# Probabilities transposed through a float32r view of the same memory, in a two-layer encoder on one core

## The chip, the core and the metric

The kernel runs on 1 core of one Trainium2 chip. The metric is the device time of one execution in microseconds (us), lower is better. The engines are TensorE (PE; its weight loads are listed apart, as PEld), VectorE (DVE), ScalarE (ACT), GpSimd (POOL) and SyncE (SP), which issues every DMA. Data is float32. "Rounded" below is float32r: four bytes as well, but an operand of this type passes TensorE in one matmul instruction, where a float32 matmul becomes two.

## What is computed

Two layers of an encoder on one sequence of 1024 tokens and 1024 channels, then a last RMSNorm. The part that the change is about is the softmax attention of three groups of heads, cut here to its core:

```
h = rmsnorm(x, norm_attn[l]); z = h @ w_in[l]        # split into q, k, v of three groups
A: 8 heads, 2 key/value heads, 64 wide:  p = softmax(q k / 8);          o = p @ v
B: 4 heads, 96 wide:                     p = softmax(q k / sqrt(96));   o = p @ v
C: 4 heads, two maps, 32 wide:           p_i = softmax(q_i k_i / sqrt(32) - slope * |i - j|)
                                         o = rmsnorm((p_0 - lam * p_1) @ v) * (1 - lam_init)
x = x + concat(o_a, o_b, o_c) @ w_out[l]
h = rmsnorm(x, norm_ffn[l])
x = x + (silu(conv3(h @ w_up)[gate]) * conv3(h @ w_up)[value]) @ w_down[l]
```

## The kernel before, in words

The program is written out by hand, one instruction list for each engine, with semaphores between them. The residual stream is kept transposed in `xT` (channels in partitions). To keep float32 accuracy with rounded operands, most products are made of three: each operand is split into a high part (rounded, by ACT) and a low part (what is left, by DVE or POOL), and `three` (L1552) multiplies high by high, low by high and high by low.

A layer has three phases. Phase 1 projects the input through 15 tiles (`project`, L1561) and stores q, k and v to DRAM. Phase 3 is the output projection and the gated MLP (`up`, L1780, and `down`, L1823), a dense stream of rounded matmuls. Phase 2, between them, is attention, and the change lies there.

Phase 2 goes through 32 units a layer: first 8 of group B, then 8 of C, then 16 of A. A unit is one head and one half (512) of the queries. Its probabilities stand in `prob[:, b, m, :]`: four blocks of 128 queries (m), queries in partitions, 1024 keys along the row, written by ACT's Exp (L929). For the product with v the keys must be in partitions, so every unit runs 8 steps s, one for each block of 128 keys. A step (`pe_unit`, L1714):

1. in some steps one block of scores of the next unit (`score_item`, L1640): 4 rounded matmuls for A, 6 for B, 2 for C;
2. four transposes of `prob` (L1730), 128 by 128 each, into one PSUM bank (4 or 5 in turn);
3. ACT copies the bank into `pth` (L991, rounded) and, in A and B, DVE makes the low part `ptl` (L1365); in C, ACT copies it as float32 into `ptf`;
4. the product with v of the step three before (`value_product`, L1683): in A and B two rounded matmuls (L1696, L1697), in C one float32 matmul, which is two instructions (L1692).

Once a unit, in step 6, four float32 transposes of the reciprocal sums follow (L1743). DVE takes the row maximum of every block of scores (L1260; with the ALiBi term in C, L1257) and, in C, mixes the two maps (L1329; one of four blocks on POOL, L712 and L714). Two PSUM banks for the transposes, two pairs for scores and four slots of `pth` keep the engines a step or two apart.

`pe.transpose(out, in_, ident)` loads the data tile as the weights and passes the identity through: one weight load and one matmul instruction in transpose mode.

Before the first layer, a start phase loads x in 8 tiles, transposes it on PE (L1536), copies it to `xT` (DVE L1148, ACT L826), makes the gained high and low parts (ACT L824, DVE L1155), squares x on ACT (L831) and takes a root (L833) and a reciprocal (DVE L1164). Then all engines meet at a fence (`meet`, L257). PE runs the first projection tile before it waits at that fence; behind it stand the transposes of the reciprocal root (L1601).

Of the kernel before, what the change touches and what calls it, by code (L numbers as in the profile page):

```python
# [17 lines left out]
F32R = mybir.dt.float32r  # L18
F16 = mybir.dt.float16
ALU = mybir.AluOpType  # L20
ACT = mybir.ActivationFunctionType
AX = mybir.AxisListType

P = 128
# [106 lines left out]
def build(nc, x_in, first_gain, w_in, w_uq, w_ukv, w_out, w_up, w_down, vecs, consts, dist, rope_a, rope_b, out):  # L131
# [12 lines left out]
    with ctx:  # L144
        def sb(stack, name, shape, dt=F32):
            return stack.enter_context(nc.sbuf_tensor(name, shape, dt))


        vec, cst = sb(ctx, "vec", [P, VW]), sb(ctx, "cst", [P, CW])
        gain0 = sb(ctx, "gain0", [P, KT])  # L150
        small = sb(ctx, "small", [P, 10])
        xsum, xroot, xinv = (sb(ctx, n, [P, TT]) for n in ("xsum", "xroot", "xinv"))
        yroot, yinv = sb(ctx, "yroot", [P, TT]), sb(ctx, "yinv", [P, TT])
# [7 lines left out]


        ph13 = ExitStack()
        xT, rstd = sb(ph13, "xT", [P, KT, T]), sb(ph13, "rstd", [P, T])

        ph1 = ExitStack()
# [33 lines left out]
        vfull0 = sb(ph2, "vfull0", [P, TT, P])  # L200
        prob1b = sb(ph2, "prob1b", [P, 2, T])
        vfull = [vfull0, sb(ph2, "vfull1", [P, TT, P])]
        prob = sb(ph2, "prob", [P, 2, 4, T])
        vst = [sb(ph2, "vst0", [P, TT, P], F32R), vst1]
        nmx = sb(ph2, "nmx", [P, 2, 8])
# [7 lines left out]
        def sem(name):  # L213
            return ctx.enter_context(nc.semaphore(name))
# [2 lines left out]
        settled = {n: sem("settled_" + n) for n in ("PE", "DVE", "Activation", "Pool", "SP")}  # L217
        const_loaded, vec_loaded = sem("const_loaded"), sem("vec_loaded")
        dve_step = sem("dve_step")

        xt_done, xt_copied, x_root, x_inverted = sem("xt_done"), sem("xt_copied"), sem("x_root"), sem("x_inverted")
        x_in_full = [sem(f"x_in_full{m}") for m in range(TT)]
# [569 lines left out]
        def _(act):  # L792
# [23 lines left out]
                    act.activation(wslot(w0h, it % 2), w, ACT.Copy).then_inc(w_hi, 1)  # L816

            act.wait_ge(const_loaded, 32)
            for t in range(KT):
                if t < KT // 2:  # L820
                    act.wait_ge(x_final, t + 1)
                else:
                    act.wait_ge(xt_done, t + 1)
                act.activation(two(xgh[:, t, :]), first_banks(t), ACT.Identity, scale=gain0[:, t:t + 1]).then_inc(xg_hi, 1)  # L824
                if t >= KT // 2:
                    act.activation(two(xT[:, t, :]), first_banks(t), ACT.Copy).then_inc(xt_copied, 1)  # L826
                if t < 2:
                    hi_item(0, t, wait=False)
# [302 lines left out]
        def _(dve):  # L1131
# [30 lines left out]
                first_lo(t)  # L1162
            dve.wait_ge(x_root, 1)
            dve.reciprocal(xinv[:, :], xroot[:, :]).then_inc(x_inverted, 1)  # L1164
            dve.sem_inc(x_final, KT // 2)
            meet(dve, 0, 0)

# [364 lines left out]
        @block.tensor  # L1532
        def _(pe):
            pe.wait_ge(const_loaded, 32)
            def first_transpose(t, m):
                return pe.transpose(ps[:, 2 * (t % 4) + m // 4, m % 4 * P:(m % 4 + 1) * P], stage[m][:, t * P:(t + 1) * P], ident)  # L1536

# [21 lines left out]
            for l in range(L):  # L1559
# [80 lines left out]
                def score_item(x, i):  # L1640
                    it, st, b = x["item0"] + i, stack[x["par"]], x["half"]
                    if i == 0 and x["half"] == 0:
                        g = x["group"]
                        pe.wait_ge(stack_full[x["par"]], (l * LOADED[0] + LOADED0[g] + LOADS[g] + x["pair"] * LOADS[g]) * 16)
                    if x["k"] == 0 and i < 2:
                        pe.wait_ge(z_ready, l * NT + NT - 1 + i)
                    pe.wait_ge(exp_done, l * NS + it - 1 + EXP_CREDIT)
                    qt = i // 2 if x["group"] == "C" else i
                    c0 = b * HALF + qt * P
                    if x["group"] == "A":  # L1650
                        rows, terms = P, ((0, 1), (0, 2))
                    elif x["group"] == "B":
                        rows, terms = 96, ((0, 2), (1, 2), (0, 3))
                    else:
                        rows, terms = P, ((2 * (i % 2), 2 * (i % 2) + 1),)
                    for n, (q, k) in enumerate(terms):
                        for kh in range(2):
                            ins = pe.matmul(score_banks(i)[:, kh, :], st[q][0:rows, c0:c0 + P], st[k][0:rows, kh * HALF:(kh + 1) * HALF],  # L1658
                                            start=n == 0, stop=n == len(terms) - 1)
                    ins.then_inc(scores_done, 1)  # L1660

                for t in range(NT):
                    project(t)
                    if t == NT - 1:
                        score_item(unit(0), 0)
                    if t == 0:
                        pe.wait_ge(fence, l * 5 + 5)
                    if t == 1:
                        squares_sum(job_no("scq", 0), 0, ones, sq[:, :], True, False).then_inc(sq_free, 1)
                    for kind, a in JOBS.get(t, []):  # L1670
                        job(kind, a)
# [42 lines left out]
                def pe_unit(x, prev, nx, after):  # L1714
                    b = x["half"]
                    for s in range(8):
# [10 lines left out]

                        transposed_free(x, prev, s)
                        for m in range(4):
                            ins = pe.transpose(ps[:, 4 + s % 2, m * P:(m + 1) * P], prob[:, b, m, s * P:(s + 1) * P], ident)  # L1730
                        ins.then_inc(trans_done, 1)
                        if s >= LAG:
                            value_product(x, s - LAG)
# [233 lines left out]
```

## Time and profile before

| | us |
|---|---|
| median of 3 runs | 2973.75 |
| range of the 3 runs | 2973.37 to 2975.53 |
| profiled execution, its own time | 2976.88 |
| its span | 2975.0 |
| PE busy in the span | 2885.8 (97%) |
| DVE busy | 1996.5 (67%) |
| ACT busy | 1319.3 (44%) |
| POOL busy | 462.1 (16%) |
| units of phase 2, layer 1 | 255.5 to 680.1 |
| units of phase 2, layer 2 | 1716.7 to 2141.2 |

The span is the profile's length of the execution, from its first to its last instruction; 1.9 us of the execution's time lie outside it. "Busy" counts an instruction from start to end; matmuls overlap one another, so that the pace of a stream is read from the starts in the timeline and not from the mean duration. The two phase-2 stretches are given from the first to the last unit's L1743 transposes.

### The profile page before, as it was taken

Reading aid. Unit: us, or ns where it says so; the run is one execution under the profiler, and the core shown is the slowest. Engines: PE = TensorE matmul, PEld = TensorE weight load, DVE = VectorE, ACT = ScalarE, POOL = GpSimd, SP = SyncE. Lnnn points to the kernel's source line nnn. Section 1 sums busy time; section 2 is a strip of 40 time slices with the busy share of each in tenths; the row PEclk is TensorE's granted clock in tenths of the full one; section 3 lists DMA queues with packets and bytes.
Section 4 is the critical chain, followed back from the end, with each engine's and each line's share of the span. In section 5 each row is a group of like instructions: output and inputs, shape, how many; then the busy total and the mean of one; then the engine's idle time right before and its main releaser. Section 6 shows DMA issues by size and latency. Waiting matters only on the chain.

```text
span 2975.0 us, 36854 instructions
## 1 busy us (share of the span) xinstructions
PE 2885.8 (97%) x13552; PEld 2308.7 (78%) x13552; DVE 1996.5 (67%) x2316; ACT 1319.3 (44%) x1843; POOL 462.1 (16%) x243
## 2 busy tenths in 40 slices
PE   7999889999999999999999998899999999999998
PEld 5777656888888888888877785578888888888887
DVE  3987887992465555556678878889716565565555
ACT  4326888993322212221333387889824222212223
POOL 1211332223300000000131123322341000000002
PEclk9999999999999999999999999999999999999999
DMA  5455333432112111111135643234312111112102
GB/s 198 152 170 127 79 82 67 88 78 97 43 60 68 43 42 57 42 42 42 41 133 195 171 98 72 64 86 95 110 43 71 43 56 43 42 42 59 54 29 57
DMA packets 236532, 236.67 MB, mean 80 GB/s; under 512 B 59520, under 2 KB 199680, under 8 KB 236416
## 3 DMA queue, kind: packets, MB, share of 16 engines
q1 hardware_dynamic: 236416, 235.13, 27.9%
q8 instruction: 72, 1.18, 0.2%
q14 instruction: 44, 0.36, 0.0%
HBM read 184.24 MB, written 50.86 MB: 79 GB/s over the span
## 4 chain that ended last, share of the span: by engine, by line
PE 82%; DVE 10%; issue 4%; ACT 3%; DMA 1%; SPq 0%; POOL 0%; ACTq 0%; DVEq 0%
PE ps L1819 31%; PE ps L1834 16%; PE ps L1556 11%; PE ps L1658 8%; PE ps L1730 6%; PE ps L1696 3%; PE ps L1697 3%; DVE ps L1257 2%; PE ps L1692 2%; PE ps L1799 1%; DVE r L1242 1%; PE ps L1743 1%; DVE prob L1329 1%; PE ps L1587 1%; DVE r L1285 0%
## 5 line engine op out<-in xcount | busy, mean ns | idle before, releaser
L1658 PE MATMUL ps<-stack 128*128 128x512 f32 (+1 forms) x1152 | 344.6, 416 | 44.7 <-ACT prob L929 19.1
L1455 DVE TENSOR_TENSOR xT<-ps,xT 128x512 f32<-128x512 f32 x352 | 241.4, 690 | 210.3 <-PE ps L1834 210.0
L1658 PEld LDWEIGHTS ps<-stack 128*128 128x128 f32 (+1 forms) x1152 | 204.8, 189 | 155.7 <-ACT prob L929 51.7
L1730 PEld LDWEIGHTS ps<-cst,prob 128*128 128x128 f32 x2048 | 254.1, 142 | 88.9 <-issue 19.5
L1730 PE MATMUL ps<-cst,prob 128*128 128x128 f32 x2048 | 310.1, 274 | 7.7 <-issue 4.0
L929 ACT ACTIVATE prob<-ps,nmx 128x1024 f32<-128x1024 f32 x256 | 284.6, 1112 | 22.8 <-PE ps L1730 12.3
L1365 DVE TENSOR_TENSOR ptl<-ps,pth 128x512 fp32r<-128x512 f32 x384 | 259.1, 685 | 48.9 <-ACT pth L991 42.1
L1420 DVE SCALAR_TENSOR_TENSOR cv<-u,vec,cv 128x1024 f32<-128x1024 f32 x176 | 225.8, 1283 | 89.0 <-ACT cv L1070 78.7
L1082 ACT ACTIVATE ah<-cv 128x1024 fp32r<-128x1024 f32 x44 | 46.7, 1061 | 528.9 <-DVE cv L1433 528.9
L1819 PE MATMUL ps<-xgh,w0h 128*128 128x512 f32 x704 | 274.9, 390 | 0.0
L1819 PE MATMUL ps<-xgl,w0h 128*128 128x512 f32 x704 | 274.0, 389 | 0.0
L1819 PE MATMUL ps<-xgh,w0l 128*128 128x512 f32 x704 | 274.0, 389 | 0.0
L1260 DVE TENSOR_REDUCE nmx<-ps 128x1 f32<-128x1024 f32 x192 | 233.8, 1218 | 57.7 <-PE ps L1658 56.2
L1070 ACT ACTIVATE cv<-u,vec 128x1024 f32<-128x1024 f32 x88 | 109.6, 1246 | 349.4 <-DVE u L1414 348.6
L991 ACT ACTIVATE pth<-ps 128x512 fp32r<-128x512 f32 x384 | 228.9, 596 | 67.9 <-PE ps L1730 58.9
L1834 PE MATMUL ps<-ah,dnh 128*128 128x512 f32 x640 | 249.2, 389 | 0.0
L1834 PE MATMUL ps<-al,dnh 128*128 128x512 f32 x640 | 249.1, 389 | 0.0
L1834 PE MATMUL ps<-ah,dnl 128*128 128x512 f32 x640 | 249.1, 389 | 0.0
L1819 PE MATMUL ps<-xgl,w1h 128*128 128x512 f32 x640 | 249.1, 389 | 0.0
L1819 PE MATMUL ps<-xgh,w1h 128*128 128x512 f32 x640 | 249.1, 389 | 0.0
L1819 PE MATMUL ps<-xgh,w1l 128*128 128x512 f32 x640 | 249.1, 389 | 0.0
L1414 DVE TENSOR_TENSOR u<-ps,rstd 128x512 f32<-128x512 f32 x176 | 118.4, 687 | 189.8 <-PE ps L1819 189.7
(252 smaller groups left out, 5558.1 us busy)
## 6 DMA issues: line engine op xcount, KB each, us to landing
wraw<-in_w_up SPq DMA_DIRECT2D x88, 512.0 KB, 5.0
draw<-in_w_down SPq DMA_DIRECT2D x22, 1024.0 KB, 4.9
stack<-ka_d SPq DMA_DIRECT2D x64, 256.0 KB, 5.6
wraw<-in_w_in SPq DMA_DIRECT2D x30, 512.0 KB, 4.3
vst<-v_d SPq DMA_DIRECT2D x48, 256.0 KB, 3.8
x_d<-xT SPq DMA_DIRECT2D x2, 4096.0 KB, 17.4
wraw<-in_w_out SPq DMA_DIRECT2D x16, 512.0 KB, 5.2
stack<-qc_d SPq DMA_DIRECT2D x64, 128.0 KB, 3.5
```

Of the source, the lines that this page charges most:

```text
L929: act.activation(two(dst), score_banks(i), ACT.Exp, bias=nmx[:, b, i:i + 1], scale=scale, accum_out=rsum[:, b, i:i + 1]).then_inc(exp_done, 1)
L991: act.activation((ptf if x["group"] == "C" else pth)[:, s % NPT, :], ps[:, 4 + s % 2, :], ACT.Copy).then_inc(pt_hi, 1)
L1260: dve.tensor_reduce(nmx[:, b, i:i + 1], src, AX.XY, ALU.max, negate=True).then_inc(max_done, 1)
L1365: dve.tensor_tensor(ptl[:, s % NPT, :], ps[:, 4 + s % 2, :], pth[:, s % NPT, :].bitcast(F32), ALU.subtract).then_inc(pt_lo, 1)
L1414: ins = dve.tensor_tensor(u[:, c, 1 + b * HALF:1 + (b + 1) * HALF], ps[:, base + 2 * c + b, :], rstd[:, b * HALF:(b + 1) * HALF], ALU.mult)
L1420: return dve.scalar_tensor_tensor(cv[:, c, :], u[:, c, k:k + T], vec[:, bass.ds(f + (V_CONV + 2 * k * FT + c * FT), 1)], cv[:, c, :], ALU. ...
L1455: ins = dve.tensor_tensor(xs, ps[:, 4 + j % 4, :], xs, ALU.add)
L1556: ins = pe.matmul(outs[b], a, x_[:, b * HALF:(b + 1) * HALF], start=start and n == 0, stop=stop and n == 2)
L1658: ins = pe.matmul(score_banks(i)[:, kh, :], st[q][0:rows, c0:c0 + P], st[k][0:rows, kh * HALF:(kh + 1) * HALF], start=n == 0, stop=n == le ...
L1730: ins = pe.transpose(ps[:, 4 + s % 2, m * P:(m + 1) * P], prob[:, b, m, s * P:(s + 1) * P], ident)
L1819: ins = pe.matmul(ps[:, base + 2 * c + b, :], a[:, o:o + P], x_[:, k, b * HALF:(b + 1) * HALF], start=k == 0 and n == 0, stop=k == KT - 1 ...
L1834: ins = pe.matmul(ps[:, 4 + j % 4, :], a[:, f, t * P:(t + 1) * P], x_[:, slot + f, b * HALF:(b + 1) * HALF], start=n == 0, stop=n == 5)
```

## The change

The four transposes of `prob` in each step read the same bytes through a second tensor, `prob_r`, of type float32r, with a rounded identity `ident_r` and the output bank seen as float32r. `prob_r` is laid over `prob` by allocating it on a stack that is closed again before `prob` is allocated; `prob` itself is still written as float32. The other transposes (L1536, L1601, L1636, L1711, L1743, L1860) stay as they are.

`ident_r` is made at the start by an ACT copy, and PE's first instruction waits for it. A test is added in the start phase: after the first projection tile PE transposes one 128 by 128 block of `xT` twice into bank 6, once as float32 and once through the rounded view; DVE subtracts the two, multiplies the difference by 1e12 and adds it to that block of `xT`. The four DVE instructions stand between the reciprocal L1164 and the fence, each waits for the one before, and the first waits for PE.

```diff
+        ident_r = sb(ctx, "ident_r", [P, P], F32R)
...
+        same13 = ExitStack()
+        xT_r = sb(same13, "xT_r", [P, KT, T], F32R)
+        same13.close()
         xT, rstd = sb(ph13, "xT", [P, KT, T]), sb(ph13, "rstd", [P, T])
...
+        same = ExitStack()
+        prob_r = sb(same, "prob_r", [P, 2, 4, T], F32R)
+        same.close()
         prob = sb(ph2, "prob", [P, 2, 4, T])
...
             act.wait_ge(const_loaded, 32)
+            act.activation(ident_r[:, :], ident, ACT.Copy).then_inc(ident_rounded, 1)
...
             dve.reciprocal(xinv[:, :], xroot[:, :]).then_inc(x_inverted, 1)
+            dve.wait_ge(twice_transposed, 1)
+            step(dve.tensor_copy(r[:, 0:P], ps[:, 6, 0:P]))
+            step(dve.tensor_tensor(r[:, 0:P], ps[:, 6, P:2 * P], r[:, 0:P], ALU.subtract))
+            step(dve.tensor_scalar(r[:, 0:P], r[:, 0:P], 1.0e12, None, ALU.mult))
+            step(dve.tensor_tensor(xT[:, 0, 0:P], xT[:, 0, 0:P], r[:, 0:P], ALU.add))
             dve.sem_inc(x_final, KT // 2)
             meet(dve, 0, 0)
...
             pe.wait_ge(const_loaded, 32)
+            pe.wait_ge(ident_rounded, 1)
...
+                    if t == 0 and l == 0:
+                        pe.wait_ge(xt_copied, KT // 2)
+                        pe.wait_ge(xg_lo, KT)
+                        pe.transpose(ps[:, 6, 0:P], xT[:, 0, 0:P], ident)
+                        pe.transpose(ps[:, 6, P:2 * P].bitcast(F32R), xT_r[:, 0, 0:P], ident_r[:, :]).then_inc(twice_transposed, 1)
                     if t == 0:
                         pe.wait_ge(fence, l * 5 + 5)
...
-                            ins = pe.transpose(ps[:, 4 + s % 2, m * P:(m + 1) * P], prob[:, b, m, s * P:(s + 1) * P], ident)
+                            ins = pe.transpose(ps[:, 4 + s % 2, m * P:(m + 1) * P].bitcast(F32R), prob_r[:, b, m, s * P:(s + 1) * P], ident_r[:, :])
```

On PE the number and order of the instructions in a unit stay as they were. In the start phase two lists change. The first is ACT's at the start of the program (`xgh` and `w0h` are high parts, `wraw` the weights as loaded). Before:

```order
L824 ACT_TABLE_LOAD [waits x_final]
L824 ACTIVATE xgh<-ps,gain 128x1024 [waits const_loaded]
L816 ACTIVATE w0h<-wraw 128x1024 [waits wraw_full0]
L824 ACTIVATE xgh<-ps,gain 128x1024 [waits x_final]
L816 ACTIVATE w0h<-wraw 128x1024 [waits wraw_full1]
```

And with the change:

```order
L827 ACT_TABLE_LOAD
L827 ACTIVATE ident_r<-cst 128x128 [waits const_loaded]
L833 ACTIVATE xgh<-ps,gain 128x1024 [waits x_final]
L824 ACTIVATE w0h<-wraw 128x1024 [waits wraw_full0]
L833 ACTIVATE xgh<-ps,gain 128x1024 [waits x_final]
L824 ACTIVATE w0h<-wraw 128x1024 [waits wraw_full1]
```

The function table was loaded only when the first transposed tile had been copied (`x_final`); now its load stands first and waits for nothing, since the copy of the identity is ACT's first activation.

The second is DVE's, at the end of the start phase (`r` is a scratch tile, `z` and `e` hold the first projection tiles). Before:

```order
L1155 SCALAR_TENSOR_TENSOR xgl<-ps,gain,xgh 128x1024 [waits xt_copied] x4
L1164 RECIPROCAL xinv<-xroot 128x8 [waits x_root]
L1192 TENSOR_TENSOR z<-ps,rstd 128x512 [waits fence,job_free,proj_done,r_free]
L1192 TENSOR_TENSOR z<-ps,rstd 128x512
L1182 TENSOR_TENSOR z<-ps,rstd 64x1024 [waits proj_done,z_ready]
```

And with the change:

```order
L1164 SCALAR_TENSOR_TENSOR xgl<-ps,gain,xgh 128x1024 [waits xt_copied] x4
L1173 RECIPROCAL xinv<-xroot 128x8 [waits x_root]
L1175 COPY r<-ps 128x128 [waits twice_transposed]
L1176 TENSOR_TENSOR r<-ps,r 128x128 [waits dve_step]
L1177 TENSOR_SCALAR r<-r 128x128 [waits dve_step]
L1178 TENSOR_TENSOR xT<-xT,r 128x128 [waits dve_step]
L1206 TENSOR_TENSOR z<-ps,rstd 128x512 [waits dve_step,fence,job_free,proj_done,r_free]
```

The four instructions of the test stand ahead of DVE's arrival at the fence.

## Rows read from the trace of the kernel before

**Rows 1.** The page, busy time of PE in the whole span.
```profile
PE 2885.8 (97%) x13552; PEld 2308.7 (78%) x13552; DVE 1996.5 (67%) x2316; ACT 1319.3 (44%) x1843; POOL 462.1 (16%) x243
```

**Rows 2.** Windows: 4 units of B, 4 of C, 10 of A; columns PE, PEld, DVE, ACT, POOL busy, clock.
```profile
269.17:322.02 52.85, 52.85 (x306) 44.23 (x304) 43.00 (x57) 43.22 (x77) 10.26 (x8) 1.00 0.40 90
373.98:444.75 70.77, 62.61 (x274) 36.27 (x273) 63.32 (x119) 58.43 (x105) 25.91 (x12) 1.00 0.31 74
518.85:632.25 113.40, 113.40 (x681) 95.14 (x680) 104.86 (x142) 106.22 (x191) 25.70 (x20) 1.00 0.43 93
```

**Rows 3.** Timeline of PE, one step of a unit of A (start, length, instructions).
```profile
502.95 0.60 PE L1730 MATMUL ps<-cst,prob 128*128 128x128 f32 x4
503.30 0.48 PE L1696 MATMUL ps<-pth,vst 128*128 128x512 f32 x1
503.62 0.39 PE L1697 MATMUL ps<-ptl,vst 128*128 128x512 f32 x1
503.85 0.60 PE L1730 MATMUL ps<-cst,prob 128*128 128x128 f32 x4
```

**Rows 4.** Timeline of the weight loads in the same step.
```profile
503.27 0.19 PEld L1696 LDWEIGHTS ps<-pth,vst 128*128 128x128 f32 x1
503.38 0.19 PEld L1697 LDWEIGHTS ps<-ptl,vst 128*128 128x128 f32 x1
```

**Rows 5.** Groups by line and shape on PE, whole span: busy, mean ns, idle before.
```profile
L1730 PE MATMUL ps<-cst,prob 128*128 128x128 f32 x2048 | 310.1, 274 | 7.7 <-issue 4.0 <-DVE ptl L1365 2.1 <-ACT prob L929 0.2
L1692 PE MATMUL ps<-ptf,vfull 128*128 128x512 f32 x256 | 131.1, 594 | 0.0
```

**Rows 6.** Timeline of PE: a float32 matmul, and rounded ones, first and fifteenth of a stream.
```profile
499.86 1.02 PE L1692 MATMUL ps<-ptf,vfull 128*128 128x512 f32 x2
...
999.63 0.39 PE L1819 MATMUL ps<-xgl,w0h 128*128 128x512 f32 x1
...
1002.80 0.39 PE L1819 MATMUL ps<-xgh,w0l 128*128 128x512 f32 x1
```

**Rows 7.** By line, weight loads: duration min/median/max in ns, first and last start.
```profile
L1730 PEld LDWEIGHTS ps<-cst,prob x2048: 137/141/369, 243.7 to 2141.9; 128*128 128x128 f32 x187
...
L1692 PEld LDWEIGHTS ps<-ptf,vfull x256: 189/191/193, 366.9 to 1962.3; 128*128 128x128 f32 x128
...
L1556 PEld LDWEIGHTS ps<-xgl,w0h x16: 187/188/188, 29.9 to 39.6; 128*128 128x128 f32 x16
...
L1536 PEld LDWEIGHTS ps<-cst,e x4: 226/228/230, 21.6 to 24.1; 128*128 128x128 f32 x4
...
L1556 PEld LDWEIGHTS ps<-xgh,w0l x2: 329/329/329, 45.4 to 45.9; 128*128 128x128 f32 x2
```

**Rows 8.** Windows: the stretch after the fence; granted clock third from the end.
```profile
43.70:47.40 3.70, 3.65 (x14) 3.20 (x15) 0.91 (x2) 2.06 (x2) 2.37 (x1) 0.57 0.74 225
```

**Rows 9.** Timeline of weight loads of float32 matmuls one column wide, first and last.
```profile
2948.17 0.30 PEld L1849 LDWEIGHTS ps<-cst,cv 128*128 128x128 f32 x2
...
2949.06 0.30 PEld L1849 LDWEIGHTS ps<-cst,cv 128*128 128x128 f32 x2
```

**Rows 10.** Timeline of ACT in a unit of C, one step.
```profile
386.95 1.11 ACT L929 ACTIVATE prob1b<-ps,nmx 128x1024 f32<-128x1024 f32 x1
...
388.06 0.59 ACT L991 ACTIVATE ptf<-ps 128x512 f32<-128x512 f32 x1
...
388.72 1.11 ACT L929 ACTIVATE prob<-ps,nmx 128x1024 f32<-128x1024 f32 x1
```

**Rows 11.** Timeline of the start phase: table load, a copy, and the fence.
```profile
17.46 1.28 ACT L824 ACT_TABLE_LOAD   x1 [17.46 <-DVE xT L1148]
...
21.11 1.21 DVE L1148 COPY xT<-ps 128x1024 f32<-128x1024 f32 x1
...
43.40 0.20 DVE L1164 RECIPROCAL xinv<-xroot 128x8 f32<-128x8 f32 x1 [8.62 <-ACT xroot L833]
...
43.75 0.51 PE L1601 MATMUL ps<-cst,xinv 128*128 128x128 f32 x3 [3.49 <-DVEq L260]
```

More of the change, by code:

```diff
@@ L219, in build @@
         dve_step = sem("dve_step")
+        ident_rounded, twice_transposed = sem("ident_rounded"), sem("twice_transposed")
         xt_done, xt_copied, x_root, x_inverted = sem("xt_done"), sem("xt_copied"), sem("x_root"), sem("x_inverted")
```

## The prediction

> **What bounds the kernel now.** I read the page first: PE is busy for 97% of the span [rows 1], so a shorter PE instruction counts wherever PE never waits. Then the windows, phase by phase of attention [rows 2]. In the four units of B (13.21 us each) and the ten of A (11.34 us each) PE's busy time equals the window: PE sets the pace. The next engine is ACT, at 43.22/4 = 10.81 us a unit in B and 106.22/10 = 10.62 in A; DVE has 10.75 and 10.49. In C (17.69 us each) PE is busy 15.65, DVE 15.83, ACT 14.61: nobody is full, and scores, maxima, exponentials and mixes wait for one another. So B can take nearly all that PE gives up, A only 11.34 - 10.62 = 0.72 us a unit, C little.
>
> Inside a step of A the timeline shows how the 0.90 us are made up [rows 3]: four transposes start at 502.95, the next four at 503.85. Three gaps between four transposes are 0.60 - 0.272 = 0.33 us, so one costs **0.110 us** (the 0.27 us of the group's row [rows 5] is its length with the drain, and they overlap). The two rounded matmuls make up the rest, 0.227 each. In the whole span PE idles only 7.7 us ahead of the 2048 transposes [rows 5].
>
> **What a transpose costs through the rounded view.** The trace shows no such transpose. Two things could set its 110 ns: passing the 128 columns of the identity, or loading the data as weights.
>
> Passing. A float32 matmul instruction over 512 columns follows its twin after 1.02 - 0.594 = 0.43 us; the rounded ones start 3.17/14 = 0.2264 us apart [rows 6]. Rounding halves the passing of one instruction. The float32 transpose's 110 ns for 128 columns is a quarter of 0.43: it passes at the float32 rate. At the rounded rate it would be 0.227/4 = 57 ns.
>
> Loading. Weight loads of float32 matmuls one column wide, where passing is nothing, start 0.89/8 = 0.111 us apart (eight loads from the first row to the last) [rows 9]. That is also 110 ns, and if a transpose's load took as long, the faster passing would be hidden behind it. But the loads of transposes are shorter: 141 ns against 188 to 191 for plain ones, rounded or not [rows 7]. With 47 ns less than the 111 of a plain one, such a load would take 64. At the lower clock level (the granted clock is 0.57 in the window after the fence [rows 8]; the transposes of 21.6 to 24.1 us are at the same spacing, twice the later one) the two last 228 and 329 ns [rows 7]: 87 more for the transpose, 141 more for the plain load. What follows the clock is smaller in the transpose's load, 87 ns at most. All of this is for float32 transposes; that the rounded one keeps the short load is the assumption on which I forecast. Bounds for one rounded transpose in a stream: 57 below, 87 above if the load is the short one, 111 if it is the plain one. I take **60**, near the lower bound, since 64 and 57 are the two readings from full clock.
>
> The Trainium skill, "TensorE: Matmul & The Clock Gate", section "LDWEIGHTS (loading the stationary operand)", gives P / 1.2 ns for P columns, 107 for 128, with no shorter case for transposes. By it the change gives nothing; that is the first rival below. Rows 9 agree with it for plain loads; the 141 against 188 of rows 7 speaks against it for transposes.
>
> Behind the fourth transpose comes the load of L1696's weights, a plain one: it starts with the last transpose (503.27) and is followed by the next load 0.11 later [rows 4]. Today the 110 ns of the last transpose hide it. Behind 60 ns, 111 - 60 = 51 stick out. A group of four so saves 4 x (110 - 60) - 51 = **149 ns**. The same page, section "Weight-path perf modes", says that fast weight load is on for 128 weights of any type but FP32; by it rounded weights would load faster and the 51 would shrink to nothing. Rows 7 show no difference, 188 rounded against 191 float32, and the sum goes by them.
>
> **The sum.** 64 units, 8 groups each, 512 groups; counts of instructions are unchanged.
> - B, 16 units: 8 x 0.149 = 1.19 us each, leaving 12.02, above ACT's 10.81. I take 14 units, since the last of each layer already prepares C: 14 x 1.19 = 16.7 us.
> - A, 32 units: PE would need 10.15, ACT has 10.62. Late next is ACT, with the copies of the transposed blocks and the exponentials. I take 0.65 of the 0.72, for 30 units (the first of each layer waits for C): 19.5 us. Bounds 0 and 0.72.
> - C, 16 units: in the part where steps follow each other evenly, ACT goes from one exponential to the next in 1.77 us, of which the exponential and a copy fill 1.11 + 0.59 = 1.70 [rows 10]. So at most 0.07 a step for some five steps, 0.35 a unit, 5.6 us. Elsewhere in the unit DVE's mixes set the pace. Bounds: 0, and 8 x 0.149 = 1.19 a unit.
> - Start, ACT: the function table's load, 1.28 us, stands in the chain from the first copied tile to the fence [rows 11]; it moves ahead of everything, into the time in which x is still on its way. Saves 1.28, since ACT's squares and root end that chain. The copy of the identity, 128 columns where a copy of 1024 takes 1.21 [rows 11], is over before x's first tile is there, and PE, which waits for it, is not held up.
> - Start, the test: PE's two transposes fit into the 3.49 us in which PE waits at the fence; without that cover they would cost 0.2. DVE's four instructions lie on the path, each waiting for the one before, and all engines wait at the fence behind them: SP with the loads of layer 1, ACT with the next high part, PE with L1601. Bounds for one: 0.20 (the reciprocal of 8 columns) and 1.21 (a copy of 1024) [rows 11]. By columns, 0.20 + (1.21 - 0.20)/8 = 0.33: 1.3 us for four, bounds 0.8 and 4.8. PE's idle time at the fence grows by that much, after which the clock is low for about 3.7 us as now. Together with the table load: 0.
>
> Sum: 16.7 + 19.5 + 5.6 = 41.8 us. The profiled execution took 2976.9, so 2935.1; the median of the runs is 3.1 lower, which gives **2932 us**, 1.4% less.
>
> **Rivals.**
> - *The load sets the pace* (no change). If the rounded transpose loads like a plain operand, it costs 111 instead of 110. For it: passing and loading both come to 110 ns today, and all rounded loads in the trace are the long kind. Against: the short load goes with the transposing, in the rows at hand. Time: 2048 x 0.001 = 2 us at most on top, nothing else, so 2974 to 2976; I take 2975. If the view changed nothing at all in how the instruction runs, the time would be the same, and so it would be if the transpose dropped low bits: that changes data, through the test even grossly, and no duration.
> - *Slower.* A rounded matmul costs a little more than its columns: 0.2264 us at full clock, where float32 passes the same 512 columns in half of 0.43 = 0.215, so 12 ns on every instruction. If this comes on top of a load of 111, for each rounded transpose, one costs 123 and a group 4 x 13 = 52 ns more. It decides from the point where load and passing together exceed 110. B 8 x 0.052 x 16 = 6.7, A 13.3, C some 2: 22 us, 2996.
> - *Half the gain.* Load of 87: a group saves 4 x 23 - 24 = 68 ns; B 7.6, A 0.54 x 30 = 16, C 3: 27 us, 2947. It belongs to the forecast's case.
> - *More than forecast.* If the load behind the group hides too, 200 ns a group: B 1.6 x 16 = 25.6, A at its cap 0.72 x 32 = 23, C up to 1.19 x 16 = 19: 68 us, 2906. The lower end.
>
> **Chances.** Forecast with its own range (2906 to 2953): 0.66. No change: 0.22. Slower: 0.12. A measurement of this kernel can tell some 0.2%, 6 us, from no change; the cases fall on one side each. The range that should hold the time 8 times in 10 runs from 2908 to 2978: it takes in the forecast's case nearly to its bound and the case of no change, and leaves out the slower one.
>
> **What would show it.** In the changed kernel's timeline four transposes of a step span (last start minus first) 0.18 us, against 0.33; the step of A without scores 0.75, not 0.90; units of B near 12.0 us, of A near 10.7, of C near 17.3; ACT above 97% busy in A, and first waits of PE for ACT's exponentials or DVE's `ptl` there. The weight loads of the rounded transposes (L1750 in the changed kernel) would last about 141 ns; 188 would mean the first rival, and an unchanged 0.33 us span too. The load of the first value matmul (L1716 there) starting with the last transpose and PE passing it only 0.11 later would show the 51 ns. At the start: the table load ahead of everything, and the wait at the fence within 1 us of today's. Spans of 0.37 or more for four transposes would be the slower rival. I am wrong on A alone if its units stay above 11.0 with the short span, which would mean a latency between ACT, DVE and PE that the busy shares do not show.

## The result, and the profile after

The changed kernel takes **2958.16 us** (median of 3 runs, 2958.13 to 2964.53) against 2973.75: ratio 0.9949, 95% interval 0.9931 to 0.9967. It is faster, by 15.6 us where 41.8 were forecast. In a later session the same program took 2962.06 against 2975.05, ratio 0.9953 (0.9936 to 0.9969). The profiled execution took 2958.13, its span is 2956.3, 18.7 less than before.

The page after, busy time [rows 1]:

```profile
PE 2867.1 (97%) x13554; PEld 2277.6 (77%) x13554; DVE 1994.1 (67%) x2320; ACT 1317.5 (45%) x1844; POOL 463.2 (16%) x243
```

Windows of the same lengths of work as [rows 2]: 4 units of B, 4 of C, 10 of A.

```profile
269.33:319.46 50.13, 50.13 (x305) 41.83 (x304) 42.26 (x57) 43.09 (x77) 10.29 (x8) 1.00 0.43 95
371.35:441.70 70.35, 61.52 (x273) 33.80 (x272) 62.88 (x117) 58.31 (x105) 25.95 (x12) 1.00 0.30 75
503.59:613.27 109.68, 109.66 (x682) 88.90 (x680) 104.00 (x141) 105.46 (x191) 25.76 (x20) 1.00 0.44 96
```

A unit of B takes 12.53 us (13.21 before), of C 17.59 (17.69), of A 10.97 (11.34). Where the 18.7 us went, from the first transposes of L1743 (L1763 after) to those of another unit, in us:

| | layer 1 before, after | layer 2 before, after | saved |
|---|---|---|---|
| first 6 units, B | 80.15, 77.21 | 80.15, 76.23 | 6.9 |
| next 8, C | 143.36, 143.41 | 143.32, 143.56 | -0.3 |
| last 17, A | 201.02, 195.48 | 201.02, 195.93 | 10.6 |
| up to the first unit, between the layers, behind the last | 255.54, 255.26 | 1036.65 and 833.79, 1035.96 and 833.26 | 1.5 |

Timeline of PE after, a step of B without scores (start, length), then its weight loads. Steps of A without scores read the same (0.84 and 0.82 from 504.95 and 507.55 us on).

```profile
308.75 0.46 PE L1750 MATMUL ps<-ident_r,prob_r 128*128 128x128 f32 x4
309.05 0.46 PE L1716 MATMUL ps<-pth,vst 128*128 128x512 f32 x1
309.35 0.39 PE L1717 MATMUL ps<-ptl,vst 128*128 128x512 f32 x1
309.58 0.45 PE L1750 MATMUL ps<-ident_r,prob_r 128*128 128x128 f32 x4
```

```profile
308.75 0.31 PEld L1750 LDWEIGHTS ps<-ident_r,prob_r 128*128 128x128 f32 x3
309.01 0.19 PEld L1716 LDWEIGHTS ps<-pth,vst 128*128 128x128 f32 x1
309.12 0.19 PEld L1717 LDWEIGHTS ps<-ptl,vst 128*128 128x128 f32 x1
309.35 0.54 PEld L1750 LDWEIGHTS ps<-ident_r,prob_r 128*128 128x128 f32 x4
```

The step takes 0.83 us; in [rows 3], a step of A with the same instructions, it was 0.90. Four transposes last 0.46 instead of 0.60. The loads say what holds them: three in 0.31 us, one of 0.14 long, so (0.31 - 0.14)/2 = **0.085 us** from load to load, and the plain one of L1717 comes 0.11 behind that of L1716, as in [rows 4].

The changed line by its instructions, and by what PE waited for ahead of it:

```profile
L1750 PEld LDWEIGHTS ps<-ident_r,prob_r x2048: 137/140/370, 241.5 to 2123.8; 128*128 128x128 f32 x187
...
L1750 PE MATMUL ps<-ident_r,prob_r x2048: 220/246/628, 241.9 to 2123.8; 128*128 128x128 f32 x187
...
  issue: 29.5, 66
  DVE ptl L1379: 23.1, 48
```

The last line gives us and times. It counts the waits of the weight loads (19.5 us) and of the matmuls (3.7 us) together; before, the same view gave 12.5 us in 43 waits.

The load still lasts 140 ns, as the float32 one did [rows 7], though they now follow one another at 85 and not at 109. A load's length did not tell its pace.

The start phase after:

```profile
0.73 1.28 ACT L827 ACT_TABLE_LOAD   x1 [0.73 <-PEq L1981]
...
41.55 0.20 DVE L1173 RECIPROCAL xinv<-xroot 128x8 f32<-128x8 f32 x1 [8.62 <-ACT xroot L842]
41.67 0.24 DVE L1175 COPY r<-ps 128x128 f32<-128x128 f32 x1
41.94 0.29 DVE L1176 TENSOR_TENSOR r<-ps,r 128x128 f32<-128x128 f32 x1
42.27 0.23 DVE L1177 TENSOR_SCALAR r<-r 128x128 f32<-128x128 f32 x1
42.53 0.29 DVE L1178 TENSOR_TENSOR xT<-xT,r 128x128 f32<-128x128 f32 x1
...
43.12 0.76 PE L1616 MATMUL ps<-cst,xinv 128*128 128x128 f32 x5 [3.69 <-DVEq L268]
```

The reciprocal comes 1.85 us earlier than in [rows 11] (41.55 against 43.40), the test takes 42.82 - 41.67 = 1.15 us, and the first transposes behind the fence start 0.63 earlier (43.12 against 43.75).

### The profile page after: what moved, and what is told of

Same layout as the page of the kernel before. It is cut to its first block, busy times and chain, and to the rows that moved or that the text cites. A ratio compares the mean times of both kernels' runs of the same rounds, so it can differ in the third digit from the quotient of the medians.

```text
span 2956.3 us, 36863 instructions
## 1 busy us (share of the span) xinstructions
PE 2867.1 (97%) x13554; PEld 2277.6 (77%) x13554; DVE 1994.1 (67%) x2320; ACT 1317.5 (45%) x1844; POOL 463.2 (16%) x243
## 4 chain that ended last, share of the span: by engine, by line
PE 84%; DVE 8%; issue 4%; ACT 2%; DMA 0%; SPq 0%; ACTq 0%; DVEq 0%
PE ps L1839 31%; PE ps L1854 16%; PE ps L1571 13%; PE ps L1673 9%; PE ps L1750 5%; PE ps L1716 4%; PE ps L1717 3%; DVE ps L1271 2%; PE ps L1712 2%; PE ps L1819 1%; PE ps L1602 1%; PE ps L1763 1%; DVE r L1299 0%; DVE r L1293 0%; DVE r L1256 0%
## 5 line engine op out<-in xcount | busy, mean ns | idle before, releaser
L1750 PEld LDWEIGHTS ps<-ident_r,prob_r 128*128 128x128 f32 x2048 | 231.7, 142 | 101.1 <-issue 23.5
L1750 PE MATMUL ps<-ident_r,prob_r 128*128 128x128 f32 x2048 | 246.2, 244 | 11.3 <-issue 6.0
```

The costliest lines, as they stand in the source:

```text
L1750: ins = pe.transpose(ps[:, 4 + s % 2, m * P:(m + 1) * P].bitcast(F32R), prob_r[:, b, m, s * P:(s + 1) * P], ident_r[:, :])
```

## The experiments

Theory: the rounded view shortens the passing, the load of the next transpose then sets PE's pace, and what A and C take of it is set by their other engines (in A by DVE's `ptl`, in C by a chain over ACT and DVE). Below, B, C and A are steady units in us (3, 4 and 10 of them), as above.

**One group alone.** The view in B alone, in C alone, in A alone; everything else as after.

```diff
-  ins = pe.transpose(... .bitcast(F32R), prob_r[...], ident_r[:, :])
+  if x["group"] in "B":   # "C", "A"
+      ins = pe.transpose(... .bitcast(F32R), prob_r[...], ident_r[:, :])
+  else:
+      ins = pe.transpose(..., prob[...], ident)
```

> The rounded view in the units of B alone; start phase and test as in the changed kernel. Theory 1 (the loads set the pace of the rounded transposes, about 85 ns each, and PE sets the pace of B): units of B at 12.5 us as with the full change, 16 units save 6.8 us against before, A stays at 11.34, time 2966. Rival (units of B gain only because A and C behind them take less load from them): B stays near 13.2.

> The rounded view in the units of C alone. Theory 1 (a chain of scores, maxima, exponentials and mixes on ACT and DVE holds C, with PE's transposes beside it): the 8 units of C take 143.4 us a layer with or without the view, time within 1 us of before less the 0.6 us of the start phase. Rival (the view helps C, and something that A or B do differently took it back in the full change): C falls by 0.35 us a unit or more, 5 us in all.

> The rounded view in the units of A alone. Theory 1 (A saves only half of what PE gives up, because DVE's low parts come late): units of A at 10.97 us, 32 units save 11 us against before, time 2962. Rival (A is held back by what B and C leave behind): units below 10.8.

| view in | median, before beside it | ratio, 95% | units B, C, A in layer 1 |
|---|---|---|---|
| B | 2971.5, 2975.77 | 0.9982 (0.9973 to 0.9992) | 12.53, 17.57, 11.34 |
| C | 2975.8, 2975.77 | 0.9998 (0.9988 to 1.0008) | 13.21, 17.55, 11.34 |
| A | 2968.31, 2975.77 | 0.9971 (0.9961 to 0.9981) | 13.21, 17.57, 10.97 |

The units of a group are faster only where the view is used in that group. In time B gives 4.3 us and A 7.5, C none that can be told: 11.7 together, where the whole change gave 15.6 and, in the later session, 13.0. Both gave less than their steady units (14 x 0.68 = 9.5 and 32 x 0.37 = 11.8; over all 16 units of B it would be 10.9, not the 6.8 of the expectation). What goes with the difference is the granted clock. The ten executions of b_only are 2966.6 us at a mean clock of 0.996, 2968.92 and 2972.42 at 0.994, and 2973.41 to 2976.37 at 0.992; the kernel before has a median of 2975.15 in those 24 of the 51 executions beside all these runs that are at 0.996. At equal clock B alone so saves 8.6. The profiled execution of b_only, from which the units come, is the slowest of the ten; between the layers it took 1040.42 us instead of 1036.65.

C does gain something, in a place that its steady units don't show: from its seventh to its eighth unit, where scores of A are made already, c_only takes 15.15 us and none_view (below, no view at all) 15.50, and some 0.6 us a layer are saved in all. That is 1.2 us of 2975.

**The start alone**: the view used nowhere in the loop (`"Z"` in the diff above), so that the loop is that of before, and the **test taken out** of after (the added DVE and PE lines at the start; the identity's copy stays).

> The start phase of the change alone: identity copied by ACT, function table loaded first, the test with its four DVE instructions; all transposes of the probabilities float32. Theory 1 (the table load gains 1.85 us and the test costs 1.2 to 1.3, so the start is worth 0.3 to 0.6 us, and all of the rest comes from the loop): first unit's transposes at 255.2 to 255.4 us after the start instead of 255.54, total 0 to 1 us below before, ratio 0.9995 to 1.0005 but for stretches of low clock. Rival (part of the measured 15.6 us comes from the start or from the placement of buffers in memory): 3 us or more below before, or units of B or A other than 13.21 and 11.34.

> The changed kernel without the test in the start phase: no second and third transposes of the block of xT, no four DVE instructions, the output then rests on the view alone. The identity's copy stays. By the trace after, the four DVE instructions and their waits take 1.2 us ahead of the fence: fence 1.3 us earlier, time 2957. If the test costs more through the low clock after PE's wait, 2955 or less.

none_view: 2975.1 against 2976.77, ratio 0.9994 (0.9985 to 1.0004); units 13.21, 17.57, 11.35; first unit at 254.77. no_test: 2961.02, ratio 0.9945 (0.9929 to 0.9962), first unit at 252.99. The start phase is worth nothing that can be told, as the sum had it; without the test the first unit comes 2.3 us earlier than after, in one execution each, and yet the total of 2961.02 is above the 2957 that were expected and no lower than after's 2958.16. And C takes 17.57 with no rounded transpose at all: the 0.1 us a unit of the changed kernel's C is not the view's.

**The pace of each kind of transpose.** Six streams of 24 instructions between the two transposes of the test, into a bank that nobody reads (each line below stands in a loop of 24; the line numbers are those of the run's kernel):

```diff
+ L1686  pe.transpose(ps[:, 7, 0:P], xT[:, 1, 0:P], ident)
+ L1688  pe.transpose(ps[:, 7, 0:HD], xT[0:HD, 1, 0:P], ident[0:HD, 0:HD])
+ L1690  pe.transpose(ps[:, 7, 0:P].bitcast(F32R), xT_r[:, 1, 0:P], ident_r[:, :])
+ L1692  pe.transpose(ps[:, 7, 0:HD].bitcast(F32R), xT_r[0:HD, 1, 0:P], ident_r[0:HD, 0:HD])
+ L1694  pe.matmul(ps[:, 7, 0:P], xgh[:, 1, 0:P], xgh[:, 2, 0:P])
+ L1696  pe.matmul(ps[:, 7, 0:2 * P], xgh[:, 1, 0:P], xgh[:, 2, 0:2 * P])
```

> The changed kernel with six streams of 24 instructions on PE in the start phase, behind the first projection tile, into a bank that nobody reads: float32 transposes 128 by 128, float32 transposes of 64 rows (128 columns loaded, 64 passed), the same two rounded, then plain rounded matmuls passing 128 and 256 columns. Theory 1 (a transpose's load takes some 85 ns in either type, passing 109 in float32 and some 57 rounded): spacings 109, 85, 85, 85, then 109 to 111 and about 120. Rival (the short load is short only in float32, the rounded view lengthens it): 109, 57 to 64, 85, 85, then the same. The start phase is longer by the streams, some 14 us.

Timeline of the weight loads:

```profile
39.28 2.65 PEld L1686 LDWEIGHTS ps<-cst,xT 128*128 128x128 f32 x24
42.10 1.57 PEld L1688 LDWEIGHTS ps<-cst,xT 64*128 64x128 f32 x24 [0.17 <-issue]
43.74 2.09 PEld L1690 LDWEIGHTS ps<-ident_r,xT_r 128*128 128x128 f32 x24
45.90 2.08 PEld L1692 LDWEIGHTS ps<-ident_r,xT_r 64*128 64x128 f32 x24
48.02 4.90 PEld L1694 LDWEIGHTS ps<-xgh 128*128 128x128 f32 x24
```

A stream's length less one load of 0.14, over 23: float32 transposes of 128 columns passed come 0.109 us apart, with 64 passed 0.062. Rounded ones come 0.085 apart with 128 passed and 0.084 with 64. So the float32 load of 128 columns takes 62 ns at most and, with 128 passed, passing sets the pace; the rounded transpose takes **85** whatever is passed. That stream of 64 passed has half the rows in its data too; for the rounded type rows and passing together change 1 ns. The theory of one load time for both types fell; the rival held. That the 85 are the load, and no other fixed cost of a rounded transpose, is argued: the number of columns loaded was never varied. For it speaks that the next load in the loop, a plain one, starts right behind (309.01, where loads from 308.75 on at 0.085 would give 309.005). The plain loads of L1694 are of no use here, since the clock falls under them (third number from the end; 0.73 is a stretch partly at each level):

```profile
44.00:47.00 3.00, 3.00 (x37) 2.93 (x35) 0.00 (x0) 0.00 (x0) 0.00 (x0) 1.00 0.00 0
47.00:50.00 3.00, 3.00 (x24) 2.96 (x23) 0.00 (x0) 0.00 (x0) 0.00 (x0) 0.73 0.02 5
50.00:53.00 3.00, 3.00 (x16) 3.00 (x15) 0.00 (x0) 0.00 (x0) 0.00 (x0) 0.50 0.00 0
```

**What holds A.** DVE's low part of `ptl` over 256 of 512 columns in A; in another run, ACT's copy to `pth` over 256. What is left out keeps old values. The cut shows the first; `w` is 256 in A and 512 in B.

```diff
- dve.tensor_tensor(ptl[:, s % NPT, :], ps[:, 4 + s % 2, :], pth[...], ALU.subtract)
+ dve.tensor_tensor(ptl[:, s % NPT, 0:w], ps[:, 4 + s % 2, 0:w], pth[..., 0:w], ALU.subtract)
```

> The changed kernel; in A, DVE makes the low part for the first 256 of 512 columns only (the rest of the products uses old low parts), which takes some 0.25 us off DVE eight times a unit. Theory 1 (DVE's low part, at the end of the chain transpose, ACT copy, low part, is what PE waits for in A): units of A fall from 10.97 to PE's own 10.66. Rival (ACT, 10.55 us busy, holds A): they stay above 10.9.

> The changed kernel; in A, ACT copies the first 256 of 512 columns of each transposed block only (the rest of the products uses old high parts), some 0.25 us less on ACT eight times a unit, DVE as it was. Rival (ACT holds A): units of A fall to 10.66. Theory 1 (DVE holds A): they fall by less, to some 10.85, since only the latency ahead of DVE shrinks.

Windows of ten units of A, with the half `ptl`, then with the half `pth`:

```profile
525.01:632.14 107.13, 107.13 (x681) 89.31 (x680) 85.86 (x141) 104.79 (x191) 25.75 (x20) 1.00 0.45 98
```

```profile
526.00:635.77 109.77, 109.77 (x682) 88.92 (x680) 104.73 (x141) 91.78 (x191) 25.75 (x20) 1.00 0.43 95
```

The unit falls from 10.97 to 10.71 with less DVE work and stays at 10.98 with less of ACT's, whose busy time fell by 1.4 us a unit (10.66 was expected of the first, some 10.85 of the second). In half_ptl_a the waits of PE for `ptl` go as well, over the whole span:

```profile
  DVE ptl L1380: 9.5, 14
```

9.5 us in 14 waits, against 23.1 in 48. In the ten units alone it is one wait a unit: 4.1 us in 10 waits after, 3.9 in 10 with the half `pth`, none with the half `ptl`, and 1.5 in 9 before. The wait stands in the step ahead of L1763. So DVE holds A, by 0.26 us a unit; 10.71 is near what PE needs for itself. The busy time of PE does not show this: it is 109.66 of 109.68 us in A after, and the wait of its weight loads is hidden under the end of the matmul before. Totals, one run each: 2951.94 and 2958.93.

**What holds C.** DVE's mixing of the two maps over the first half of the keys, the second half left as the first map alone; once with the rounded view, once with float32 transposes in C.

```diff
- dve.scalar_tensor_tensor(prob[:, b, i, :], second_map(i), rinv[:, b, c], prob[:, b, i, :],
+ dve.scalar_tensor_tensor(prob[:, b, i, 0:HALF], second_map(i)[:, 0:HALF], rinv[:, b, c], prob[:, b, i, 0:HALF],
```

> The changed kernel; in C, DVE mixes the two maps on 512 of 1024 columns only (the rest of the probabilities is the first map alone), 3 times 0.64 us less on DVE a unit. Theory 1 (DVE's mixes hold the slow part of a unit of C): units of C fall from 17.5 to some 16.2. Rival (the chain over ACT's exponentials holds it): above 17.0.

> As half_mix_c (DVE's mixes in C only over the first half of the keys, so the second half of C's probabilities stays unmixed), but C's transposes read float32 again. Theory (in C, PE's shorter step is worth something only once DVE's mixes are out of the way; a group of four saves 0.07 us, eight groups 0.56 us a unit): unit of C 16.6 to 17.0 us, against 16.45 with the rounded view, since PE (busy 15.4 of 17.6) becomes the near bound. Rival (C's steps are held by ACT's chain or by latencies, with or without the mixes, so the view is worth nothing there): unit of C 16.40 to 16.50, as with the view.

Windows of four units of C, rounded, then float32:

```profile
370.58:436.37 65.79, 60.41 (x274) 33.99 (x273) 56.49 (x117) 57.91 (x105) 25.92 (x12) 1.00 0.34 80
```

```profile
369.45:436.33 66.88, 61.38 (x274) 36.59 (x273) 57.44 (x117) 58.36 (x105) 25.93 (x12) 1.00 0.33 79
```

16.45 and 16.72 us a unit (16.45 and 16.61 in layer 2; layer 2 is the fair pair, since both have a stretch of low clock ahead, which the next experiment shows to matter). With the mixes as they are, C takes 17.57 with or without the view; with lighter ones the view is worth 0.16, of the 8 x 0.074 = 0.59 that PE gives up. So the mixes hold 1.1 us of a unit, and even behind lighter ones most of what PE gives up is lost; what holds the rest of C was not looked for. One run each: 2943.03 and 2948.0.

**The same two programs again**, to see what comes and goes by execution.

> The changed kernel once more, unaltered. Theory (the stretches at the lower clock at the start of C and of A, and after the last unit, come and go by execution and not by program): they stand at other places or have another length than in the first profile, units of B and A stay at 12.53 and 10.96, total within 3 us of 2958. Rival (they belong to the program, by where PE idles): the same stretches at 250, 355 to 365, 665, 1805 to 1815 and 2115 us, within 5 us.

> The kernel before once more, unaltered, profiled. In the first profile it shows no low clock between 245 and 675 us, and C at 17.69 us a unit; in the start phase alone (none_view), with the same loop, C takes 17.57 and the clock falls at 355 to 370. Theory (both come and go by execution): this profile shows C at 17.57 in at least one layer, or a stretch of low clock at C's start, and the time scatters by 3 us and more. Rival (both are the program's own, by where buffers lie in memory or by what runs at the start): C at 17.69 in both layers, no low clock near 360 and 1810, 2974 to 2977.

before_again: 2974.97 beside 2975.05 (0.9998, 0.9988 to 1.0007). C took 17.70 in layer 1 and **17.58 in layer 2 of one execution**, so the difference of 0.12 belongs to no program. Windows, granted clock third from the end; before_again at the start of C in layer 1 and 2:

```profile
355.00:370.00 15.00, 11.01 (x54) 6.74 (x53) 13.15 (x26) 12.10 (x22) 7.46 (x4) 1.00 0.12 36
1820.00:1830.00 10.00, 8.39 (x31) 6.28 (x32) 7.32 (x14) 7.14 (x13) 5.33 (x3) 0.66 0.03 7
```

The clock at C's start and the pace of C go together. Where it is not low (layer 1), 19.86 us lie between L1743 of the last unit of B and of the first of C, and 17.86 to the second; where it is low (layer 2), 21.15 and 17.39. The units behind are alike to 0.02. So the whole 0.12 a unit is 0.48 us of one unit, the one after the slow one, divided by four. All 28 layers of the 14 profiles with full mixes fall in these two kinds: 4 without low clock there (17.86 to 17.89), 24 with it (17.31 to 17.46).

none_view, with the loop of before, at the start of C and between the layers:

```profile
355.00:370.00 15.00, 12.24 (x48) 8.48 (x48) 11.90 (x25) 11.30 (x20) 6.75 (x3) 0.77 0.10 29
1700.00:1715.00 15.00, 12.00 (x44) 8.99 (x43) 9.02 (x11) 7.96 (x14) 0.00 (x0) 0.77 0.98 245
```

After, between the layers, and after_again in the same stretch:

```profile
1690.00:1710.00 20.00, 16.69 (x91) 12.64 (x90) 14.77 (x17) 14.03 (x26) 0.00 (x0) 1.00 0.89 226
```

```profile
1690.00:1710.00 20.00, 17.07 (x67) 12.99 (x65) 11.37 (x13) 10.37 (x18) 0.00 (x0) 0.66 0.64 173
```

The fall near 1700 is by execution: after lacks it, after_again has it, and its stretch between the layers takes 1040.45 us instead of 1035.96, which is most of the 4 us between the two (within 3 had been expected). The other stretches come back at the same places: in after and after_again the clock is low at the start of C and in the last unit of A, in both layers. no_test and pace, with the same loop, show it there too: 8 layers of 8. The three profiles with the loop of before (before, before_again, none_view) show it at C's start in 3 layers of 6, and in the last unit of A in 3 of 6. The mean granted clock says the same of every execution: 0.993 to 0.997 in 61 of the kernel before, 0.994 to 0.996 in the ten of none_view, 0.990 to 0.994 in the 11 of after, after_again and no_test. So one stretch comes and goes by execution, and the others are more frequent in the changed loop; why was not isolated.

**A small instruction of DVE beside one of POOL.** This is read from the profiles of all runs; none was made for it. After's first unit of B to its second takes 14.07 us in layer 1 and 13.09 in layer 2, at full clock both times. Lines of layer 1, then of layer 2:

```profile
259.20 4.72 POOL L746 TENSOR_TENSOR w0l<-wraw,w0h 128x1024 fp32r<-128x1024 f32 x2 [45.93 <-ACT w0h L1027]
259.21 2.40 DVE L1328 TENSOR_TENSOR small<-small,vec 128x1 f32<-128x1 f32 x1
262.39 0.53 PE L1750 MATMUL ps<-ident_r,prob_r 128*128 128x128 f32 x4 [1.26 <-DVE ptl L1379]
```

```profile
1711.27 0.16 DVE L1328 TENSOR_TENSOR small<-small,vec 128x1 f32<-128x1 f32 x1
1713.48 0.53 PE L1750 MATMUL ps<-ident_r,prob_r 128*128 128x128 f32 x4 [0.31 <-DVE ptl L1379]
```

An instruction on one column lasts 2.40 us instead of 0.16, as long as one of POOL's two, and `ptl` behind it is late. In the 22 layers with the view in B the two start within 0.01 us of each other, and DVE's is the long one in 13 of them. In the 10 layers with float32 transposes in B, POOL starts 0.13 us or more after DVE and this never happens. The shorter steps have moved the two together; that DVE waits for POOL is the likely reading, and no run moved them apart.

**The best version put together.** The view for the transposes of the reciprocal sums too, then the same without the test.

```diff
- pe.transpose(ps[:, 7 - b, m * P:(m + 1) * P], dinv[:, m:m + 1].to_broadcast([P, P]), ident)
+ pe.transpose(ps[:, 7 - b, m * P:(m + 1) * P].bitcast(F32R), dinv_r[:, m:m + 1].to_broadcast([P, P]), ident_r[:, :])
```

> The changed kernel, and in addition the four transposes of the reciprocal sums once a unit (L1763) through a rounded view as well. Theory (a rounded transpose comes 24 ns after the one before instead of 109 minus 85): four transposes, 0.07 to 0.10 us a unit, in B's 16 units 1.1 to 1.6 us; in A, where DVE's low part holds the steps, nothing; in C nothing; total 1 to 2 us below after, 0.9995 to 0.9990 of it, near what can be told. Rival (these transposes stand before a wait of ACT and DVE for the reciprocal sums, so that their end matters in every unit): 64 units by 0.1 us, 6 us below after.

> The version put together from what the runs showed: the view in the loop and for the transposes of the reciprocal sums, the table load first, and no test. From the steady units: B 12.54, C 17.56, A 10.88 (0.08 below after in 32 units, 2.6 us), the start 1.2 us or more shorter. Theory (both savings add up, since they lie in different places): 2954 us, 0.9935 of before or 0.9987 of after. Rival (what the granted clock does at the start of C and behind phase 2 is larger than both): anything from 2950 to 2962, not to be told from after.

dinv: 2957.97 beside 2976.77, ratio 0.9934 (0.9918 to 0.9951), 3 to 6 us better than after's 0.9949 and 0.9953, with intervals that overlap. A's unit fell to 10.88, where the theory had expected nothing, and B's did not fall (12.56). dinv_no_test: **2953.89** beside 2975.05, 0.9926 (0.991 to 0.9943), against after_again's 2962.06 in the same session: 8.2 us; here B falls as well, to 12.45, and A is at 10.88. Windows of three units of B and ten of A:

```profile
266.25:303.59 37.34, 37.34 (x229) 31.11 (x228) 31.71 (x43) 32.16 (x58) 7.74 (x6) 1.00 0.31 75
522.19:631.00 108.81, 108.78 (x682) 87.98 (x680) 103.93 (x141) 104.52 (x191) 25.75 (x20) 1.00 0.44 96
```

B's units come at one of two paces some 0.09 apart (b_only shows 12.53 in one layer and 12.62 in the other), which may be why dinv shows no gain there; what sets the one or the other stays open.

## Why the prediction was wrong

The sign, the place and the mechanism were right: the passing of the transposes set PE's pace, and the view shortens it. The size was off, 15.6 for 41.8 us.

- **The step that failed: "that the rounded one keeps the short load is the assumption on which I forecast"**, and with it the 60 ns for one transpose. pace shows 62 at most for the float32 load and 85 for the rounded one. The bound of 87 stood in the text; taking the lower end was the error. Of the two readings that spoke for it, 57 was the passing, and 64 came from how long float32 loads last, which doesn't tell their pace. The bound of 87 is near the 85 by luck: it was a bound for the float32 load, which takes 62 at most, and before's window from 20 to 26 us reads a granted clock of 1.00, so that only their spacing puts the 228 ns, from which the bound is made, at the lower level. A group then saves, by the forecast's own formula, 4 x (110 - 85) - (111 - 85) = 74 ns and not 149. The step without scores saved 0.90 - 0.83 = 0.07, the whole unit of B 0.68/8 = 0.085 a group (0.59/8 = 0.074 in the layers where it takes 12.62). The passage of the forecast on half the gain, with its load of 87, describes what happened; its 2947 is then 11 too low: A and C gave less than it has, and the last two points below took some.
- **A**: forecast 0.65 a unit, with ACT next in line; measured 0.37. PE for itself needs 10.71 and not 10.15, which is the load again, and DVE's `ptl` adds the other 0.26. That ACT is late next was wrong, although ACT is the busier (105.46 of 109.68 against 104.00): the one that delivers last in a step was found by halving each, not from the shares. Ahead of the 2048 transposes the waits for `ptl` are 23.1 us, 12.5 before.
- **C**: forecast 5.6 us, measured some 1.2 (c_only's units beside none_view's), which no total can tell. The 0.07 us a step were read as room in ACT's chain, and nothing of them came; the mixes on DVE, named for "elsewhere in the unit", hold most of a steady unit.
- **B**: 14 x 0.68 = 9.5 us by the steady unit where 16.7 stood: the failed step.
- **Start**: 0 forecast, 0.3 measured to the first unit. Its parts were right: the test 1.15 us for 1.3, and with the table load moved the reciprocal comes 1.85 earlier where 1.28 were put; what gave the other 0.57 stays open.
- **Not in the forecast: DVE beside POOL.** After's layer 1 loses 14.07 - 13.09 = 1.0 us between its first two units of B, at full clock.
- **Not in the forecast: the clock.** With steady units alone, after should save 9.5 in B and 32 x 0.37 = 11.8 in A, 21 us. The span saved 18.7, of which 1.5 lie outside the attention units, and the median 15.6. Seventeen units of A would take 201.02 - 17 x 0.37 = 194.7 and took 195.5 and 195.9: 0.8 and 1.2 more than before's last units had lost already. At the start of C the first two units took 38.16 and 38.35 instead of 37.72: 0.4 and 0.6. Together 3 us; with the 1.0 above, 21.3 - 4.0 + 1.5 = 18.8. This is an estimate from differences, not shown by taking the clock's fall away, which was not tried. One comparison bears it out: the 11 executions of the kernel before (of the same 51) at a mean clock of 0.994 have a median of 2979.62, the changed one at 0.994 took 2958.16 and 2959.2, and that is 20 to 21 us.

The signs named in the prediction: the span of four starts is 0.46 - 0.25 = 0.21 us, between 0.18 and 0.33, the step 0.83 between 0.75 and 0.90, so that they told the size. The units came out at 12.53, 10.97 and 17.59 where 12.0, 10.7 and 17.3 were named, and the late one in A was DVE's `ptl`, the second of the two named. The sign that misled was the load's duration: 140 ns was to mean a short load, and it came with a pace of 85. "The load sets the pace" was nearer in its mechanism and wrong in its 111.

The Trainium skill, "TensorE: Matmul & The Clock Gate", section "LDWEIGHTS (loading the stationary operand)", gives P / 1.2, 107 ns for 128 columns. The trace agrees for plain loads (0.11 from 309.01 to 309.12) and not for transposes of either type (62 at most, and 85). By it the change would have given nothing, and by the short load 42 us; the measured pace lies between.

## What to carry to other kernels

Before an instruction's type is changed, measure its pace in the new type in a stream of its own: a stream with half the columns passed tells the load from the passing in one run. In these runs a float32 transpose is bound by passing (0.109 us with 128 passed, 0.062 with 64), and through a rounded view by something fixed, most likely the load (0.085 and 0.084). The view is worth 24 ns a transpose in a stream of them, and 74 to 85 ns a group of four in this loop, where PE never waits. Where three engines are nearly full (PE 100%, ACT 96%, DVE 95% in A), the busiest is not always the one that holds the step; halve each one's work in turn before a stage's gain is priced. And when steps get shorter, look for small instructions that now meet a long one of another engine.

## What the runs showed that was not expected

- The pace that a transpose's load allows depends on its type: 62 ns or less in float32 and 85 rounded, for the same bytes and the same recorded length of 140 ns (pace).
- The granted clock fell from 1.00 to 0.50, from the upper of its two levels to the lower (2.4 and 1.2 GHz), though PE read busy without a gap: 96 transposes in a row from 39.4 to 48.0 us, then plain matmuls, under which it fell (pace). In the changed loop it is low at the start of C and in the last unit of A in 8 layers of 8, in before's loop in 3 of 6 each; the cause was not isolated.
- In one and the same execution of the kernel before, C ran at 17.70 us a unit in one layer and 17.58 in the other. All of it is 0.48 us of one unit behind a stretch of low clock: a difference of 0.1 a unit between two profiles need not be the change's.
- A DVE instruction on 128x1 took 2.40 us instead of 0.16 when it started within 0.01 us of one of POOL on 128x1024, in 13 layers of 22. It costs 1.0 us each time, only in kernels with the view in B.
